# First contraction chunk cut in two, and the S5 output matmuls of the second pair moved one unit on

**Profile.** The page is one execution under the profiler, slowest core; times in us unless marked ns, Lnnn a source line. Parts: engine busy times, 40 slices in busy tenths (PEclk is TensorE's granted clock), DMA queues, the critical chain, the costliest instruction groups (busy, mean ns, idle before and its releaser), DMA issues.

```text
span 2005.9 us, 37602 instructions
## 1 busy us (share of the span) xinstructions
PE 1925.8 (96%) x14410; PEld 1752.1 (87%) x14410; DVE 1130.8 (56%) x1535; ACT 824.6 (41%) x1110; POOL 393.3 (20%) x431
## 2 busy tenths in 40 slices
PE   4799999999999999999999899999999999999995
PEld 0688888888888999989999889999988899999995
DVE  2556676654554667866668675556754233333444
ACT  2343333222222544455444454776753233323342
POOL 1000000000000566665685470000000000000000
PEclk8899999999999999999999999999999999999998
DMA  9999999999999444343443345444448867787443
GB/s 389 359 378 354 366 352 355 341 352 339 356 350 358 135 133 141 106 132 127 140 132 112 121 139 173 153 167 163 147 166 310 295 256 271 264 290 258 163 148 124
DMA packets 132049, 472.17 MB, mean 235 GB/s; under 512 B 15425, under 2 KB 18433, under 8 KB 131921
## 3 DMA queue, kind: packets, MB, share of 16 engines
q1 hardware_dynamic: 125712, 448.38, 62.4%
q0 software_dynamic: 4480, 16.01, 2.2%
q10 hardware_dynamic: 1728, 6.07, 0.8%
HBM read 461.68 MB, written 8.72 MB: 235 GB/s over the span
## 4 chain that ended last, share of the span: by engine, by line
PE 80%; DVE 5%; issue 4%; DMA 4%; POOL 3%; ACT 2%; DVEq 0%; POOLq 0%; SPq 0%; ACTq 0%
PE m L415 16%; PE m L417 15%; PE m L416 15%; PE m L459 8%; PE m L461 7%; PE m L460 7%; PE aux L429 6%; DMA ada<-in_ada 3%; PE aux L553 2%; PE aux L521 1%; DVE w_lo L897 1%; DVE x L1285 1%; DMA out_o_s<-stage_s 1%; PE aux L502 0%; POOL s_tmpp L1357 0%
## 5 line engine op out<-in xcount | busy, mean ns | idle before, releaser
L415 PE MATMUL m<-h_hi,w_hi 128*128 128x320 f32 x2560 | 806.6, 315 | 5.9 <-DVE w_lo L897 5.3
L417 PE MATMUL m<-h_hi,w_lo 128*128 128x320 f32 x2560 | 793.4, 310 | 0.0
L416 PE MATMUL m<-h_lo,w_hi 128*128 128x320 f32 x2560 | 793.3, 310 | 0.0
L897 DVE TENSOR_TENSOR w_lo<-w_raw,w_hi 128x1024 fp32r<-128x1024 f32 x325 | 415.3, 1295 | 490.7 <-ACT w_hi L585 489.8
L585 ACT ACTIVATE w_hi<-w_raw 128x1024 fp32r<-128x1024 f32 x325 | 339.9, 1055 | 483.9 <-PE m L417 458.0
L415 PEld LDWEIGHTS m<-h_hi,w_hi 128*128 128x128 f32 x2560 | 482.9, 189 | 43.3 <-issue 30.0
L416 PEld LDWEIGHTS m<-h_lo,w_hi 128*128 128x128 f32 x2560 | 483.1, 189 | 0.8
L417 PEld LDWEIGHTS m<-h_hi,w_lo 128*128 128x128 f32 x2560 | 483.0, 189 | 0.0
L459 PE MATMUL m<-h_hi,w_hi 128*128 128x320 f32 x1024 | 324.2, 317 | 6.2 <-DVE h_lo L952 6.2
L461 PE MATMUL m<-h_hi,w_lo 128*128 128x320 f32 x1024 | 317.4, 310 | 0.0
L460 PE MATMUL m<-h_lo,w_hi 128*128 128x320 f32 x1024 | 317.3, 310 | 0.0
(11 more groups left out here) (250 smaller groups left out, 1639.6 us busy)
## 6 DMA issues: line engine op xcount, KB each, us to landing
w_raw<-in_w SPq DMA_DIRECT2D x456, 512.0 KB, 4.5
ada<-in_ada SPq DMA_DIRECT2D x288, 512.0 KB, 6.1
gate_ring<-in_ada SPq DMA_DIRECT2D x96, 512.0 KB, 5.3
x_head<-in_x ACTq DMA_DIRECT2D x8, 640.0 KB, 12.8
x<-in_x POOLq DMA_DIRECT2D x8, 640.0 KB, 5.7
out_y<-x SPq DMA_DIRECT2D x6, 640.0 KB, 3.5
part_b<-b_x POOLq DMA_DIRECT2D x8, 344.0 KB, 6.2
pad_b<-part_b POOLq DMA_DIRECT2D x4, 688.0 KB, 5.7
```

The costliest lines, as they stand in the source:

```text
L415: mm(out, w_hi, hi[:, k, :], start=k == 0, stop=False)
L416: mm(out, w_hi, lo[:, k, :], start=False, stop=False)
L417: last = mm(out, w_lo, hi[:, k, :], start=False, stop=k == nk - 1)
L897: tt(W_LO[:, c % RING], RAW[:, c % RING].rearrange("p (k n) -> p k n", k=2), W_HI[:, c % RING].bitcast(F32), SUB).then_inc(w_lo_done, 1)
```

**Timings so far.**

| | us |
|---|---|
| time, median of 3 runs (2005.96 to 2007.44) | 2007.44 |
| the profiled execution's own time | 2007.49 |
| its span | 2005.9 |
| TensorE matmul busy | 1925.8 (96%) |
| VectorE busy | 1130.8 (56%) |
| ScalarE busy | 824.6 (41%) |
| GpSimd busy | 393.3 (20%) |
| TensorE idle until `w_ada` slabs landed | 30.2 |
| TensorE idle until GpSimd's states | 8.6 |

**Reference program.**

```python
mod = c @ w_ada + b_ada                     # (9, 4096) @ (4096, 12288)
shift, scale, gate = split(mod, 3)
h = rmsnorm(x, g_norm) * (1 + scale) + shift
proj = h @ w_in                             # (320, 4096) @ (4096, 10240)
a_b, a_c, a_x, a_g, b_x, b_g, c_u, c_g = split(proj)
out_a = a_b * causal_conv(a_c * a_x) * silu(a_g)
out_b = rg_lru(causal_conv(b_x)) * silu(b_g)
# S5: 64 groups of 16 channels, 64 complex states each
bu = einsum(B_bar, c_u);  hs = complex_scan(A_bar, bu)
y = gelu(re(einsum(C, hs)) + d * c_u)
out_c = y * sigmoid(y @ w_glu + b_glu) * silu(c_g)
x = x + gate * (concat(out_a, out_b, out_c) @ w_out)
return rmsnorm(x, g_final), and the new states
```

**Modification.**

- The first four contraction tiles are taken as two parts of two. The first `w_ada` chunk has 16 slabs, each of which holds two contraction tiles by 512 columns (eight matmuls of 128 columns instead of four of 256); a second such chunk, and the first full one, stand between the first 16 head slabs.
- The first 16 head slabs are 512 columns wide and two tiles deep, eight for each part, with two evictions each; there are 144 evictions in the head instead of 128 (112 of the later form and 32 of the first).
- The S5 parameter work of the head moves one step later, and its scratch tiles are laid out anew.
- The loops over the A blocks are written out on TensorE, ScalarE and VectorE (GpSimd's loop stays).
- The second pair of S5 output matmuls of unit u stands behind slab 1 of unit u + 1, instead of behind slab 15 of its own; the add of the skip term follows there, and ScalarE's sign flip of C goes from slab 5 to slab 7.

```diff
+HALF = 2 * HGROUPS
+PARTS = [(0, 2), (2, 2)] + [(HK * n, HK) for n in range(1, HSTEPS)]
+STARTS = [0, HGROUPS] + [HSL * n for n in range(1, HSTEPS)]
+UNITS = 2 * HALF + N_H - HALF
...
+ADA_0 = KT // 2
+ADA_END = [ADA_0 * (n + 1) for n in range(2)] + [KT * (n + 2) for n in range(HSTEPS)]
...
+        MOD_AT = {5: 1, 13: 2, **{HSL * (j - 2) + 13: j for j in range(3, len(PARTS) + 1)}}
+        spread = [q * 5 // 8 for q in range(8)] + [5 + q // 2 for q in range(16)] + [
+            HSL - 3 + q for q in range(16 * (HSTEPS - 1))]
+        pairs_after = {n: [q for q in range(len(spread)) if spread[q | 1] == n] for n in range(N_H)}
...
-            def ada_slab(n, bank):
-
+            def ada_slab(n):
+
+                j = [n < end for end in ADA_END].index(True)
                 slot, landed, _ = ada_place(n)
+                i = n - ([0] + ADA_END)[j]
+                if i == 0 and j >= 2:
+                    pe.wait_ge(mod_done, j - 1)
                 pe.wait_ge(ada_landed[slot], 16 * landed)
-                k = n % KT
-                for r in range(4):
-                    last = mm(A0[bank][32 * r:32 * r + 32, 0:CW], CT[:, k, :], ADAX[slot][:, r, :], start=k == 0,
-                              stop=k == KT - 1)
+                if j < 2:
+                    for kk in range(2):
+                        k = 2 * i + kk
+                        for r in range(4):
+                            last = mm(A0[j % 2][32 * r:32 * r + 32, 0:P], CT[:, k, :],
+                                      ADAX[slot][:, 2 * kk + r // 2, r % 2 * P:r % 2 * P + P], start=k == 0,
+                                      stop=k == KT - 1)
+                else:
+                    for r in range(4):
+                        last = mm(A0[j % 2][32 * r:32 * r + 32, 0:CW], CT[:, i, :], ADAX[slot][:, r, :], start=i == 0,
+                                  stop=i == KT - 1)
                 last.then_inc(ada_used, 1)
...
                 for q in pairs_after[n]:
-                    j = 1 + q // 16
-                    if q % 16 == 0 and j >= 2:
-                        pe.wait_ge(mod_done, j - 1)
-                    for m in (KT + 2 * q, KT + 2 * q + 1):
-                        ada_slab(m, j % 2)
+                    ada_slab(ADA_0 + 2 * q)
+                    ada_slab(ADA_0 + 2 * q + 1)
+
+            def summed(e):
+
+                if 2 <= e < HALF + 2:
+                    pe.wait_ge(hda_free, e - 2 + 1)
+                if e >= HALF + 2:
+                    pe.wait_ge(hdv_free, e - 2 - HALF + 1)
...
+                if n in STARTS:
+                    pe.wait_ge(h_lo_done, STARTS.index(n) + 1 + 1)
+                if n < HALF:
+                    k0, nk = PARTS[n // HGROUPS]
+                    for b in range(BLK):
+                        if b % 2 == 0:
+                            summed(2 * n + b // 2)
+                        out = M[:, b, 0:T]
+                        for kk in range(nk):
+                            w_hi = W_HI[:, s_, kk, b * P:(b + 1) * P]
+                            w_lo = W_LO[:, s_, kk, b * P:(b + 1) * P]
+                            mm(out, w_hi, H_HI[:, k0 + kk, :], start=kk == 0, stop=False)
+                            mm(out, w_hi, H_LO[:, k0 + kk, :], start=False, stop=False)
+                            last = mm(out, w_lo, H_HI[:, k0 + kk, :], start=False, stop=kk == nk - 1)
+                        if b == 1:
+                            last.then_inc(half_done, 1)
+                else:
+                    summed(n + HALF)
+                    for b in range(2):
+                        out = M[:, 2 * (n % 2) + b, 0:T]
+                        for kk in range(HK):
+                            k = HK * (n // HSL) + kk
+                            at_ = kk % 2 * HC + b * P
+                            w_hi = W_HI[:, s_, kk // 2, at_:at_ + P]
+                            w_lo = W_LO[:, s_, kk // 2, at_:at_ + P]
+                            mm(out, w_hi, H_HI[:, k, :], start=kk == 0, stop=False)
+                            mm(out, w_hi, H_LO[:, k, :], start=False, stop=False)
+                            last = mm(out, w_lo, H_HI[:, k, :], start=False, stop=kk == HK - 1)
...
-            for n in range(24):
-                ada_slab(n, 0)
+            for n in range(12):
+                ada_slab(n)
...
-            for n in range(24, KT):
-                ada_slab(n, 0)
+            for n in range(12, ADA_0):
+                ada_slab(n)
...
-            with pe.Fori(0, N_A) as u:
...
+            def s5_out(u, pair):
+
+                if pair == 0:
+                    pe.wait_ge(cc_ready, u + 1)
+                    pe.wait_ge(y_sum, u + 1)
+                pe.wait_ge(hs5_done, 4 * u + 2 * pair + 2)
+                for n in range(2):
...
+                last.then_inc(y_done, 1)
+
+            for u in range(N_A):
                 for c in range(SPG):
                     slab(SLAB_A + u * SPG, c, KT, Q_A + u, H_HI, H_LO, T, after_head=True)
+                    if c == 1 and u > 0:
+                        s5_out(u - 1, 1)
...
-                    if c in (8, 15):
-                        pair = c // 15
-                        if pair == 0:
-                            pe.wait_ge(cc_ready, u + 1)
-                            pe.wait_ge(y_sum, u + 1)
-                        pe.wait_ge(hs5_done, 4 * u + 2 * pair + 2)
-                        for n in range(2):
-                            for par in range(2):
-                                j = 2 * pair + par
-                                last = mm(A0[2][32 * j:32 * j + 32, 0:SW], CC[:, n, j, :], HRI[par][:, n, :],
-                                          start=n == 0, stop=n == 1)
-                        last.then_inc(y_done, 1)
+                        s5_in_(u, c // 3)
+                    if c == 8:
+                        s5_out(u, 0)
+            s5_out(N_A - 1, 1)
...
+            def first_sums(e):
+
+                if e == 0:
                     act.wait_ge(acc_clear, 10)
-                act.wait_ge(slab_done, n + 1 + 1)
-                row, few = head_place(n)
-                bk = 2 * (n % 2)
+                if e % 2 == 0:
+                    act.wait_ge(half_done, e // 2 + 1)
+                else:
+                    act.wait_ge(slab_done, e // 2 + 1 + 1)
+                row, few = head_place(e)
+                bk = 2 * (e % 2)
                 fn(row, M[:, bk:bk + 2, 0:TP], ACT.Copy)
                 fn(few, MS[:, bk:bk + 2], ACT.Copy).then_inc(hda_free, 1)
...
-                    first_sums(n - 1)
+                if 1 <= n <= HGROUPS:
+                    first_sums(2 * n - 1)
...
-                if n == 4 * HSL + 2:
+                if n < HGROUPS:
+                    first_sums(2 * n)
+                if n in MOD_AT and MOD_AT[n] < len(PARTS):
+                    h_hi(MOD_AT[n])
...
-                        if c == 5:
+                        if c == 7:
...
-                        if m == 3 and c == 5:
+                        if m == 3 and c == 8:
...
-                if l == 14 and st_ < HSTEPS - 1:
-                    h_lo(st_ + 1)
+                if HGROUPS < n <= HALF:
+                    sums(2 * n - 1)
+                if n > HALF:
+                    sums(n - 1 + HALF)
+                if n - 1 in MOD_AT and MOD_AT[n - 1] < len(PARTS):
+                    h_lo(MOD_AT[n - 1])
                 head_lo(n + 2)
+                if HGROUPS <= n < HALF:
+                    sums(2 * n)
...
+            def add_skip(u):
+
+                dve.wait_ge(y_done, 2 * u + 2 + 1)
+                stt(CST[:, u, :], CST[:, u, :], col(C_S5D + u), A0[2][:, 0:SW], MUL, ADD).then_inc(y_sum, 1)
...
+                        if c == 5 and u > 0:
+                            add_skip(u - 1)
...
-                    dve.wait_ge(y_done, 2 * u + 2 + 1)
-                    stt(CST[:, u, :], CST[:, u, :], col(C_S5D + u), A0[2][:, 0:SW], MUL, ADD).then_inc(y_sum, 1)
+                    if u == N_A - 1:
+                        add_skip(u)
```

More of the change, by code:

```diff
@@ L171, in build @@
         s = o
-        TT = at("s5_tmp", o_h + 16 * T, 14, TW)
+        o_tt = o_h + 20 * T
+        TT = []
+        for n in range(14):
+            width = TW if n in (0, 1, 2, 5, 6, 9) else SBW
+            TT.append(at(f"s5_tmp{n}", o_tt, width)[:])
+            o_tt += width
+        assert o_tt <= o_h + KT * T
         SQ = at("x_sq", o_h, 2, 4 * T)
@@ L341, in s5_batch @@
                 for n in range(3):
-                    sp.dma_start(TT[:, n, 0:SBW], a["rep"][:, n, SBW * i:SBW * (i + 1)]).then_inc(s5_in, 16)
+                    sp.dma_start(TT[n][:, 0:SBW], a["rep"][:, n, SBW * i:SBW * (i + 1)]).then_inc(s5_in, 16)
                     if i == 0:
-                        sp.dma_start(TT[:, n, SBW:TW], a["rep"][:, n, 8 * P:REP]).then_inc(s5_in, 16)
+                        sp.dma_start(TT[n][:, SBW:TW], a["rep"][:, n, 8 * P:REP]).then_inc(s5_in, 16)
                 for n in range(2):
```

(156 more changed lines are left out.)

40 lines of the change are left out of this document (9 added, 31 removed).

**Estimate beforehand.** The prediction took the kernel as waiting for data until 64 us, then bound by a full TensorE with two stalls for GpSimd in the A blocks: 2007.4 - 8 - 9 = 1990 us, 1978 to 2002 in 8 cases of 10.

**Outcome.** About level: a run takes 0.39% less time than it did.

| | before | after |
|---|---|---|
| time, median | 2007.44 us | 1999.54 us (6 runs, 1996.65 to 2002.88) |
| profiled span | 2005.9 us | 1997.4 us |
| first head matmul | 70.2 us | 48.5 us |
| first matmul of the A blocks (end of the head) | 655.3 us | 649.9 us |
| first matmul behind the A blocks | 1198.4 us | 1190.4 us |

The ratio after to before is 0.9961, 95% interval 0.995 to 0.9973: 8 us faster, where 17 were forecast. By the two traces the head gave 5.4 us, the A blocks 2.6 us (543.1 us long before, 540.5 us after), and the rest next to nothing.

What follows compares the result with a forecast made beforehand.

Steps and rivals of the forecast that it cites:

- 8 us in the first 16 head slabs: Head start: 22.6 us sooner, less 10 for moved matmuls and 4 for DMA and eviction waits, brings about 8 us.
- 9 us in the A blocks: A blocks: GpSimd's two stalls cost some 13 us with the clock's share; 9 us of it was taken as gain.
- two slabs of grace cover each wait: A blocks: two slabs, about 7 us, cover each TensorE wait for GpSimd's states; its chain can ask for some back.
- the forecast's sum: Whole kernel: 2007.4 us less 8 at the start and 9 in the A blocks, 1990 us.
- 16 slabs fewer before the first head matmul are 22.6 us: Head start: 8.4 MB less to load at 371 GB/s, 22.6 us, so the head starts near 48 us.
- Their matmuls, twice as many and half as wide, cost 7.4 to 14.9 us, taken as 10: Behind the head start: at least 7.4 us on full TensorE, 14.9 if time doesn't fall with width; 10 taken.
- DMA waits and eviction waits take 4 us: First 16 head slabs: DMA waits come back in part and 16 more evictions queue; 4 us for both.
- the bytes due by slab 16 stayed the same: First 16 head slabs: bytes due by their end are unchanged, so DMA waits return in part, within the 4 us.

**Why the gain was half of what was forecast.**

**The main cause.** The change was forecast to bring 8 us in the first 16 head slabs and 9 us in the A blocks, and brought 5.4 and 2.6. The large miss is the A blocks. The step that failed is "two slabs of grace cover each wait", from which the forecast took 9 us: the forecast took TensorE's own wait for GpSimd's state as the whole cost and moved it out of the way. But ScalarE, too, waited for that state, 11.1 us before and 10.7 us after, ahead of the rounding of the next weights and of the copies that free the PSUM banks. TensorE needs both a moment later. So the two stops stayed, under another name: TensorE stood idle 6.2 us at each, against 4.5 and 4.8 before.

- With the pair of output matmuls put back alone, the kernel took 1998.92 us against 1999.54 for the changed kernel: the move is worth nothing in it.
- With ScalarE's wait put behind its bank copies alone, both stops went and the kernel took 1990.95 us. That this is the forecast's sum is in part chance: the A blocks then gave 11.5 us instead of 9, some 4 of them by an effect that the forecast didn't name (below).
- With ScalarE's wait moved so and the pair put back at its old place it took 2005.52 us. So the moved pair is worth 14.6 us, but only once the second engine's wait is out of the way; and that wait moved without the pair gave nothing either (ratio to the kernel before 0.9989, against 0.9951 with both at their old places).
- With GpSimd's staging copies behind the state, the state came 5.3 us sooner, each stop shrank to 3.8 us, and the kernel took 1994.85 us. That rules out the fetching of written-out code as the cause of the stops. Part of their root is GpSimd's staging copy, which waits 7.1 us for VectorE's convolution; what is left of them is GpSimd's wait for the state's input, again from VectorE.

On the mechanism, the Trainium skill, page "PSUM — Partial Sum Buffer", section "Engine vs sequencer instructions", says that ScalarE's queue is strictly first in, first out. The trace agrees: ScalarE's rounding starts at 848.05 us, 0.47 us after the start of the step that had waited.

**Where the A blocks' 2.6 us came from.** Not from the pair. Writing out ScalarE's loop removed four table loads of 1.28 us, two in each pass. The first stood at the loop's head, between the last table step and the inputs of the first unit, where TensorE stood 2.3 us and then had 3.4 us at half clock. The kernel before with that loop alone written out took 2005.37 us against 2007.86 (ratio 0.9982, 0.9971 to 0.9993), and its first output pair came 37.3 us into the A blocks instead of 39.5, as in the changed kernel (37.1). In the changed kernel the first pass so gained 2.4 us and the second 1.9 (from the first output pair of unit 3 to that of unit 4 65.5 us instead of 67.4), and the first of the two stops, which had grown, took 2.6 us back (75.1 us instead of 72.5 from the first pair of unit 2 to that of unit 3). The forecast put the written-out loops at nothing. The Trainium skill, page "ScalarE activation tables: per-element evaluation and per-set limits", section "Table sets in the compiler and the runtime", says that table loads are placed per block, which fits a load at the entry of a loop's body; written out, there is none. The Trainium skill, page "ScalarE: Activation LUTs", section "What ACT_TABLE_LOAD costs", gives about 1283 ns for a load, and the trace shows 1283.

**The head, term by term.**

- "16 slabs fewer before the first head matmul are 22.6 us": right, it came 21.7 us sooner.
- "Their matmuls, twice as many and half as wide, cost 7.4 to 14.9 us, taken as 10": mis-sized a little. Four such slabs took 1.88 us, so 16 took 7.5 us; the time fell with the width.
- "DMA waits and eviction waits take 4 us": mis-sized, by more than half. What is left of the 21.7 us after 7.5 and the net 5.4 is 8.8 us. In the first full chunk each head slab comes with four `w_ada` slabs, five transfers of 0.52 MB in 6.4 us at 409 GB/s, where TensorE needs 5.4 us (3.5 for the slab, 1.9 for the four). This lasts eight slabs. With half the bytes of that chunk left out, head slab 16 began 8.0 us sooner and the kernel took 1990.39 us. The waits for evictions were 1.5 us in all. The S5 parameter work, which the change moves one step later, wasn't put back alone.
- One trace of each kernel carries the 5.4 us. Four other kernels with the same head began the A blocks at 647.9 to 650.7 us (649.9 in the changed kernel), and the other kernel with the old head at 653.5 (655.3 in the kernel before), so the 5.4 and the 8.8 are good to some 2 or 3 us.

The forecast had seen that the bytes due by slab 16 stayed the same, but set no rate beside them. These are 80 slabs of 0.52 MB and the first rows of x, 47 MB. Before, they had 148 us; after, TensorE could have been at slab 16 by about 134 (an estimate, 147.8 - 21.7 + 7.5; with half the bytes of the chunk it was 134.3), and the DMA wasn't. One reason is that it ran at a 0.60 share just behind the start (207 GB/s from 53 to 60 us), where its queue waited up to 5.3 us at a time for TensorE to be done with a `w_ada` slab and free its buffer. The Trainium skill, page "Perfetto Trace Analysis", section "Roofline", bounds one core by its 16 DMA engines at about 435 GB/s together; the trace's best windows show 409 to 416.

**What to carry to other kernels.**

Before moving a wait out of one engine's program, look for every engine that waits for the same event: the next in line can keep the stop, and the profile may then call it "issue". Read ScalarE's and VectorE's timelines at the stop, and ask what stands behind their wait in program order. And a start cut short only pays as far as the bytes due a little later fit in the shorter time: set bytes against the measured rate for each stretch, not for the whole.

**What the runs showed of the hardware.**

- A matmul of 128 columns in a 32-column strip took half the time of one of 256 (64 records in 1.88 us against 32 in 1.86 us), so no floor per instruction showed at this size.
- Written-out code of eight A units cost TensorE nothing that can be seen: from the first output pair of unit 0 to that of unit 1 it took 64.3 us in the loop (694.83 to 759.14 us) and 64.2 us written out (687.03 to 751.27 us).
- At each stop of TensorE of 4.2 to 6.2 us, or right behind it, the granted clock was at its lower level (1.2 GHz) for 3.4 to 10.2 us: for 3.4 and 6.8 us in the kernel before, for 10.2 and 6.8 at the longer stops of the changed kernel.
- A table load took 1.28 us each of the times that it was run, and a loop of ScalarE ran one at the head of each pass and another at the next table step, which the same code written out did without.
